# Turned keys taken ahead of the next tile's key chain, and two weight waits instead of one, in a transformer block's query and key preparation

## The diff under test

On TensorE and SyncE, the semaphore of the three loads becomes two: the query matmuls of tile 0 wait for `wqa` and `wqb`, and the first key and value matmul waits for `wkv`. The loads keep their order on the queue. On VectorE, the two instructions that take the previous tile's turned keys move from behind the key chain of tile i to ahead of it. No instruction of an engine is added or removed, but for the second wait.

```diff
-                for t, src in ((wqa[:], ...), (wqb[:], ...), (wkv[:], ...)):
-                    sp.dma_start(t, src).then_inc(w_in, 16)
+                sp.dma_start(wqa[:], a["mla_w_q_up"][0, 0:P, :]).then_inc(q_w_in, 16)
+                sp.dma_start(wqb[:], a["mla_w_q_up"][0, P:QR, :]).then_inc(q_w_in, 16)
+                sp.dma_start(wkv[:], a["mla_w_kv_up"][0]).then_inc(kv_w_in, 16)
...
-                pe.wait_ge(w_in, 48)
+                pe.wait_ge(q_w_in, 32)
...
                         if i:
                             pe.wait_ge(v_taken, i)
                             pe.wait_ge(k_scaled, i)
+                        else:
+                            pe.wait_ge(kv_w_in, 16)
...
                         if i + 1 < NT:
                             take_low(i + 1)
+                    if i:
+                        for j in range(2):
+                            ps, sem = bank(("k", i - 1, j), dve)
+                            nc.vector.tensor_scalar(kT[:, 4 * j:4 * j + 4, (i - 1) * P:i * P], ...).then_inc(sem, 1)
+                    if i < NT:
                         dve.wait_ge(k_rooted, i + 1)
                         do(nc.vector.reciprocal(rk[:, i], rk[:, i]))
...
-                    if i:
-                        for j in range(2):
-                            ps, sem = bank(("k", i - 1, j), dve)
-                            nc.vector.tensor_scalar(kT[:, 4 * j:4 * j + 4, (i - 1) * P:i * P], ...).then_inc(sem, 1)
-                    if i < NT:
                         dve.wait_ge(q_squared, i + 1)
```

More of the change, by code:

```diff
@@ L1661, in mla_prepare @@
         ps_q, ps_kv, ps_t = psum(ctx, nc, "prep_q", 2), psum(ctx, nc, "prep_kv", 2), psum(ctx, nc, "prep_t", 4)
-        turned, w_in, q_made, kv_made, tables_made = [c.sem(f"prep_{n}") for n in (
-            "turned", "weights_in", "q_made", "kv_made", "tables_made")]
+        turned, q_w_in, kv_w_in, q_made, kv_made, tables_made = [c.sem(f"prep_{n}") for n in (
+            "turned", "q_weights_in", "kv_weights_in", "q_made", "kv_made", "tables_made")]
         k_squared, k_summed, k_rooted, k_scaled, k_ready = [c.sem(f"prep_k_{n}") for n in (
@@ L1686, in _ @@
             def _(sp):
-                for t, src in ((wqa[:], a["mla_w_q_up"][0, 0:P, :]), (wqb[:], a["mla_w_q_up"][0, P:QR, :]),
-                               (wkv[:], a["mla_w_kv_up"][0])):
-                    sp.dma_start(t, src).then_inc(w_in, 16)
+                sp.dma_start(wqa[:], a["mla_w_q_up"][0, 0:P, :]).then_inc(q_w_in, 16)
+                sp.dma_start(wqb[:], a["mla_w_q_up"][0, P:QR, :]).then_inc(q_w_in, 16)
+                sp.dma_start(wkv[:], a["mla_w_kv_up"][0]).then_inc(kv_w_in, 16)
             @block.tensor
@@ L1833, in _ @@
                             take_low(i + 1)
+                    if i:
+                        for j in range(2):
+                            ps, sem = bank(("k", i - 1, j), dve)
+                            nc.vector.tensor_scalar(kT[:, 4 * j:4 * j + 4, (i - 1) * P:i * P],
+                                                    ps[:QK].rearrange("p (h t) -> p h t", t=P), side.gain[:QK],
+                                                    None, ALU.mult).then_inc(sem, 1)
+                    if i < NT:
                         dve.wait_ge(k_rooted, i + 1)
@@ L1845, in _ @@
                             wide(rk[:, i], ROPE), ALU.mult).then_inc(k_ready, 1)
-                    if i:
-                        for j in range(2):
-                            ps, sem = bank(("k", i - 1, j), dve)
-                            nc.vector.tensor_scalar(kT[:, 4 * j:4 * j + 4, (i - 1) * P:i * P],
-                                                    ps[:QK].rearrange("p (h t) -> p h t", t=P), side.gain[:QK],
-                                                    None, ALU.mult).then_inc(sem, 1)
-                    if i < NT:
                         dve.wait_ge(q_squared, i + 1)
```

## The computation

```python
def mla_mixer(c_q, c_kv, k_rope, cos, sin, q_a_norm, w_q_up, kv_a_norm, w_kv_up, q_norm, k_norm):
    q = (rms_norm(c_q, q_a_norm) @ w_q_up).reshape(B, S, MLA_HEADS, MLA_QK_DIM)        # 8 heads of 96
    kv = (rms_norm(c_kv, kv_a_norm) @ w_kv_up).reshape(B, S, MLA_HEADS, MLA_NOPE_DIM + MLA_V_DIM)
    k_nope, v = kv[..., :MLA_NOPE_DIM], kv[..., MLA_NOPE_DIM:]                         # 64 and 64
    k = jnp.concatenate([k_nope, k_r], axis=-1)                    # k_r: k_rope for every head
    q, k = rms_norm(q, q_norm), rms_norm(k, k_norm)
    q, k = (rotary embedding on the last 32 of each head)
    o = blocked_attention(q, k, v, MLA_QK_DIM ** -0.5)
```

## Where the time went without the edit

| what | value |
|---|---|
| median of 3 runs | 3220.7 us (3216.05, 3220.7, 3224.7) |
| the profiled execution's own time | 3223.78 us |
| its span, first to last instruction | 3222.0 us |
| mean granted TensorE clock | 0.971 |
| TensorE matmul busy | 92% of the span |
| the stage of the change | 458.4 to 562.5 us of the span |

### One profiled run, no edit

How to read it: one execution, slowest core, us unless ns; L and a number is a source line. 1 busy time by engine, 2 the same in 40 slices (tenths; PEclk the granted TensorE clock), 3 DMA queues, 4 the chain that set the end, 5 groups by cost and what they waited for, 6 DMA issues and landing times. The chain is left out here.

```text
span 3222.0 us, 36940 instructions
## 1 busy us (share of the span) xinstructions
PE 2950.7 (92%) x14268; PEld 2209.0 (69%) x14268; DVE 1855.7 (58%) x2555; ACT 1158.2 (36%) x1704; POOL 359.5 (11%) x431
## 2 busy tenths in 40 slices
PE   7998778999999898987876799999999999999998
PEld 7887764666878586332322788788888878888887
DVE  4124865886753685111111753756784778787878
ACT  3442334665443441100001322135542363434344
POOL 0002012211100000111111000001110011111110
PEclk8999898999999999999998899999999999999999
DMA  3111100201631138999999412146655555566563
GB/s 102 45 51 14 11 15 1 105 1 43 169 123 60 39 75 341 419 420 421 420 420 361 137 66 55 66 151 163 177 146 193 151 118 118 126 129 126 124 134 88
DMA packets 187806, 476.86 MB, mean 148 GB/s; under 512 B 48485, under 2 KB 62437, under 8 KB 160752
## 3 DMA queue, kind: packets, MB, share of 16 engines
q1 hardware_dynamic: 137616, 371.08, 31.2%
q0 software_dynamic: 48880, 99.43, 16.0%
q10 hardware_dynamic: 1152, 4.19, 0.3%
HBM read 438.68 MB, written 53.28 MB: 153 GB/s over the span
## 5 line engine op out<-in xcount | busy, mean ns | idle before, releaser
L2199 PE MATMUL mlp_ps<-mlp_w_ring,mlp_a_ring 128*128 128x512 f32 x1680 | 382.8, 389 | 1.9 <-PEq L550 1.9
L2199 PEld LDWEIGHTS mlp_ps<-mlp_w_ring,mlp_a_ring 128*128 128x128 f32 x1680 | 314.9, 188 | 67.5 <-issue 2.3
L2199 PE MATMUL mlp_ps<-mlp_a_ring,mlp_w_ring 128*128 128x512 f32 x1344 | 306.4, 389 | 1.3 <-ACT mlp_normed L5000 1.3
L2199 PEld LDWEIGHTS mlp_ps<-mlp_a_ring,mlp_w_ring 128*128 128x128 f32 x1344 | 252.0, 188 | 53.7 <-issue 1.5
L3519 PE MATMUL ffn_ps<-moe_wgu,moe_rowsT 128*64 128x512 f32 x1024 | 242.6, 629 | 39.7 <-issue 19.6
L2089 ACT ACTIVATE mlp_w_ring<-mlp_raw 128x1024 fp32r<-128x1024 f32 x126 | 133.6, 1061 | 347.1 <-PE mlp_ps L2199 326.3
L3555 DVE TENSOR_TENSOR moe_hid<-ffn_ps,moe_gated 128x256 f32<-128x256 f32 x32 | 13.6, 425 | 403.2 <-ACT moe_gated L3567 403.2
L2199 PE MATMUL gates_ps<-gates_a_ring,gates_w_ring 128*128 128x512 f32 x1008 | 229.0, 389 | 0.3 <-issue 0.3
L2103 DVE TENSOR_TENSOR mlp_w_ring<-mlp_raw,mlp_w_ring 128x1024 fp32r<-128x1024 f32 x126 | 154.0, 1222 | 114.4 <-ACT mlp_w_ring L2089 114.0
L2199 PEld LDWEIGHTS gates_ps<-gates_a_ring,gates_w_ring 128*128 128x128 f32 x1008 | 189.0, 188 | 39.8 <-issue 0.7
L3519 PEld LDWEIGHTS ffn_ps<-moe_wgu,moe_rowsT 128*64 128x64 f32 x1024 | 78.6, 144 | 183.3 <-issue 160.1
(11 more groups left out here) (632 smaller groups left out, 5992.2 us busy)
## 6 DMA issues: line engine op xcount, KB each, us to landing
moe_wgu<-in_moe_w_gate_dram SPq DMA_DIRECT2D x64, 1024.0 KB, 27.6
moe_wgu<-in_moe_w_up_dram SPq DMA_DIRECT2D x64, 1024.0 KB, 28.6
moe_wd<-in_moe_w_down_dram SPq DMA_DIRECT2D x64, 1024.0 KB, 28.0
mlp_raw<-in_w_ff_dram POOLq DMA_DIRECT2D x80, 512.0 KB, 6.2
mlp_raw<-in_w_ff_dram SPq DMA_DIRECT2D x64, 512.0 KB, 3.6
m_w_raw<-in_w_in_dram SPq DMA_DIRECT2D x48, 256.0 KB, 2.8
mix_w_raw<-in_w_in_dram SPq DMA_DIRECT2D x40, 256.0 KB, 2.5
gates_raw<-in_w_in_dram POOLq DMA_DIRECT2D x20, 512.0 KB, 8.7
```

The costliest lines, as they stand in the source:

```text
L2199: ins = self.nc.tensor.matmul(self.ps[:, 4 * banks + tile], l, r, start=(opens and h == k == n == 0), stop=(h == k == 1 and n == 2), skip_ ...
```

## Expected

TensorE was taken to bound the stage by waits and a slow clock. Weights 0.85, tiles 1 to 7 20.9 (order 9.4, clock 11.5) and last tile 0.37 sum to 22.1 us off 3220.7: 3199 us, range 3191 to 3212.

## On the chip

The kernel now needs 0.75% less time.

The changed kernel took 3199.5 us in the median of 4 runs (3196.34 to 3202.02), against 3221.8 us before in the same comparison: 0.9925 of it, with an interval of 0.9912 to 0.9939, or 22.3 us less. On another chip the two stood at 3198.35 and 3220.3 us, again 0.9925 (0.9909 to 0.9941). That is faster, and well past the 0.3% that the prediction named. The forecast was 3199 us in 3191 to 3212.

The account below looks back on a forecast made before the run.

Parts of the forecast that it names:

- The waits for the turned keys: TensorE's wait for VectorE's copy in tiles 1 to 6 shrinks to 0.12 us; key-sum period from 10.16 to 8.74 us.
- The order's own worth over tiles 1 to 7: Time gained there by VectorE's earlier copy of the turned keys, without the clock: 8.5 to 10.0 us, taken as 9.4.
- The upper bound of 10.0 us: Most that VectorE's new order could gain from tile 1's to tile 7's key sum: the six waits themselves.
- The clock over tiles 1 to 7: TensorE's three slow stretches there vanish with the waits for the turned keys: 11.5 us gained, the uncertain term.
- The rule of the Trainium skill that was weighed: Clock falls need longer idle gaps than TensorE's here, so they have another cause and stay; only the order gains.
- The rival in which the falls stay: All four clock falls in the stage stay: 10.6 us gained, 3210 us; some gone, 3202 to 3206. Chance 0.24.
- ScalarE's slack: ScalarE has 0.5 us spare per tile when taking the queries before the key squares; closest rival bound, said not to bind.
- The slower rival: Key chain behind the copies frees `ps_kv` late, delaying TensorE's key and value matmuls: 11 us net loss, 3232 us. Chance 0.04.
- The weights: At tile 0, TensorE's first query matmul waits for `wqb`, not `wkv`: 0.85 us gained, between zero and 3.0.
- The added wait for `wkv`: Ahead of tile 0's first key and value matmul: costs nothing, covered by query matmuls; at most 0.87 us if uncovered.
- The fall in tile 1: Slow stretch from 472.5 to 480.5, behind TensorE's 1.9 us wait for ScalarE: left in place, no gain counted.
- The sum: Whole stage: 0.85 + 20.9 + 0.37 = 22.1 us less, reaching the end of the kernel.

Follow-up runs that it names:

- the head filled: Changed kernel with one wait for all three loads, and 22 instead of 11 filler matmuls ahead of the first query matmul: 3200.7 us, 0.9916.
- before_again: The kernel before, unchanged, run once more for a second look at its stage: 3226.4 us, stage 109.1 us.

## Looking back

### Why the prediction was right, and where it was not

**The waits for the turned keys.** Right, nearly to the hundredth. The period was forecast at 8.74 us and is 8.72; the wait left over was forecast at 0.12 us and is 0.11. The order's own worth over tiles 1 to 7 was put at 9.4 us; filled with unused matmuls, the old order needs 10.3 us more than the new one at the same clock. The upper bound of 10.0 us, the waits themselves, was a little too low: 10.44 us is the mean period of the filled kernel, 1.72 us above the new one.

**The clock over tiles 1 to 7.** Right in kind, and in size within what one execution can give. It was put at 11.5 us; against the filled old order the three executions of the kernel before lose 10.7, 10.4 and 7.2 us. That the falls follow the idle waits is now shown from both sides, in one profiled execution each: filling the waits takes the falls away with the copies as late as before, and putting a wait back into the new order brings them back. No fall of the stage followed a wait of 0.63 us in any execution. But not every long wait has a fall: the execution that the prediction read has nine waits of 1.4 us or more, that of 3.0 us for the weights among them, and four falls. The rule of the Trainium skill that was weighed, on the page "TensorE: Matmul & The Clock Gate", section "HAM oscillation — how this bites in real kernels", has idle gaps longer than these; here waits of 1.4 to 3.0 us are enough, and the measurement decides. The rival in which the falls stay has fallen.

**ScalarE's slack** of 0.5 us held. Its rows in the changed kernel, beside the earlier trace rows:

```profile
483.95 0.28 ACT L1751 ACTIVATE prep_hg_r<-prep_hg_r,eps 128x4 f32<-128x4 f32 x1
484.14 0.89 ACT L1765 ACTIVATE x<-prep_q,mla_scales 128x768 f32<-128x768 f32 x1
485.64 0.69 ACT L1770 ACTIVATE x<-prep_kv,mla_scales 128x512 f32<-128x512 f32 x1 [0.62 <-PE prep_kv L1726]
```

It takes the queries at 484.14 right behind its root, as worked out, and then waits 0.62 us for the key and value matmuls. The slower rival, a late key chain ahead of those matmuls, has no entry in the list of waits.

**The weights** are the term that was mis-sized: 0.85 us forecast. TensorE's wait went from 2.7 to 3.0 us down to 1.0 to 1.3 us, where 2.2 was named. The added wait for `wkv` costs nothing, as argued: the list after has no entry for it. The landings' own difference is 0.9 to 1.9 us in the three executions of the kernel before, and 1.4 us in the first of the changed kernel, where `wqb` landed at 463.42 and `wkv` at 464.78; without falls it is worth 1.3 us of the stage (78.9 against 77.5 us). What the step left out is that this wait too is followed by a fall in some executions: in two of three of the kernel before, with the order alone and with the old order filled. The loads alone gained 2 to 9 us. The prediction read one execution in which that wait of 3.0 us had happened to go without a fall, and priced it as a wait only.

**The fall in tile 1** was forecast to stay, because its wait of 1.9 us stays. It didn't stay in any of three executions: 3.3 us more. The wait of 1.9 us was followed by a fall in all three of the kernel before, with the order alone, with the old order filled and with the old wait in the new order; it was not in three of the changed kernel, with the loads alone and with the head filled. So a wait of this length allows a fall and doesn't force one. The wait for the weights ahead of it goes with the difference in all but one: the five executions that idled 2.6 to 3.0 us there all have the fall in tile 1, and of the six that idled 1.3 us or less, or were filled, only the one with the old wait has it. So the split of the weight wait most likely took away this fall too, although the wait in front of it stayed. Why, and what made the exception, is open.

**The sum** came out at the median to half a microsecond, and that is luck in part: the stage gained 26.4 to 31.8 us where 22.1 were forecast, and the profiled executions 25.2 us. What stands between the stage's gain and the 22 us of the medians was not settled; the executions that were only timed have no trace. The later start of the stage (2.4 us) and 1.2 us behind it are seen in the profiled ones.

### What to carry to other kernels

Where the clock of the tensor engine falls behind idle waits, a wait can cost its own length and about as much again or more: here 10.3 us of waits cost another 7 to 11 us of the stage through the clock, and a start of the query matmuls that was 1.3 us later, behind an idle wait, cost 9 us more in the execution that was profiled. Two tests tell the shares apart, each a few lines: fill the wait with unused matmuls and keep it, or put the wait back where it was taken away. One profile shows one execution's falls, so a wait that went without one should be priced both ways.

### What the runs showed of the hardware that was not expected

A wait of TensorE of 1.9 us at one and the same place was followed by 1.2 GHz in six executions and not in five. In `before_again`, and in the first of the changed kernel:

```profile
473.73 1.20 PE L1715 MATMUL prep_q<-prep_wqa,x 128*128 128x384 f32 x2 [1.95 <-ACT x L1777]
474.86 1.65 PE L1717 MATMUL prep_q<-prep_wqb,x 64*128 64x384 f32 x2
```

```profile
471.56 0.88 PE L1715 MATMUL prep_q<-prep_wqa,x 128*128 128x384 f32 x2 [1.95 <-ACT x L1779]
472.38 0.91 PE L1717 MATMUL prep_q<-prep_wqb,x 64*128 64x384 f32 x2
```

Behind a fall the engine stayed at the lower level for some 7 to 11 us with hardly a pause: 7.5 us busy of 7.5 at 0.54, and 10.5 of 10.5 at 0.51 with the order alone.
